# FFN down projections as seven block products, with the token halves normed in the other order

## The diff under test

The down projection becomes one run per FFN over both token halves, as seven block products. The blocks are: token half (2) x chunk of a pair (2) on the left, chunk of a pair x output half (2) on the right. A step is one pair of chunks, or two, in one of four sweeps: three sweeps of 11 steps with 8 tiles each, and a fourth with 5 steps of 8 tiles and one of 4. In sweeps 1 and 2 the right operands are sums: two per step on DVE (`b_sums`), one per step of sweep 2 on GpSimd (`b_diff`). The left sums, four per pair, are all made on GpSimd: two beside sweep 0 (`a_first`), two beside sweep 1 (`a_then`). Each step splits two 128x512 weight pieces and two 128x512 left pieces (before: two and one). Banks are carried over from sweep to sweep; after sweeps 0, 1 and 2 four are copied by ACT and four added or copied by DVE, and four late sums are GpSimd's (`end_pool`). Weights are loaded anew in each sweep: 512, 768, 1024 and 512 KB a step. The four reloads of `h1` are issued behind the loads of steps 2, 3, 5 and 7.

Tokens 512 to 1023 are finished by the third sweep and normed beside the fourth, in the steps that `beside_step` lists; tokens 0 to 511 come last. The recurrence's first projections take the halves in that order too. Some semaphores are merged, and a few tables of the setup move in SBUF.

The core of the diff, new functions in full where the text below speaks of them:

```diff
+LAST_SWEEP = 3 * PAIRS
+STEPS = LAST_SWEEP + (PAIRS + 1) // 2
...
+    def load_down(self, sp, s):
+        F, w, (sweep, j) = self.c.f, self.w_down, sweep_of(s)
+        to = self.piece_of(s)
+        if s < 2:
+            sp.wait_ge(F.w_lo, self.at(F_CHUNKS - 2, 4 if s else 3) + 1)
+        elif s < 4:
+            sp.wait_ge(F.prod, PRODUCTS * (self.i + 1))
+        elif sweep == 0:
+            sp.wait_ge(F.lo, 2 * self.g(s - 4) + 1)
+        elif s < PAIRS + 3:
+            sp.wait_ge(F.lo, 2 * self.g((PAIRS - 2, PAIRS - 1, PAIRS - 1)[s - PAIRS]) + 1)
+        elif sweep < 3:
+            sp.wait_ge(F.lo, 2 * self.g(s - 3) + 1)
+        elif s == LAST_SWEEP:
+            sp.wait_ge(F.lo, 2 * self.g(2 * PAIRS - 1) + 2)
+        else:
+            sp.wait_ge(F.lo, 2 * self.g(LAST_SWEEP - 1 if s == LAST_SWEEP + 1 else s - 2) + 1)
+        if sweep == 0:
+            sp.dma_start(to(0, 2).rearrange("p (c d) -> p c d", c=2), w[j, :, :, half_of(0)].rearrange("c p d -> p c d"))\
+                .then_inc(F.d_in[s % 4], 16)
+        elif sweep == 1:
+            sp.dma_start(to(0, 2), w[j, 0, :, :]).then_inc(F.d_in[(s - PAIRS) % 3], 16)
+            sp.dma_start(to(2, 3), w[j, 1, :, half_of(1)]).then_inc(F.d_in[(s - PAIRS) % 3], 16)
+        elif sweep == 2:
+            sp.dma_start(to(0, 2), w[j, 0, :, :]).then_inc(F.d_in[(s - PAIRS) % 3], 16)
+            sp.dma_start(to(2, 4), w[j, 1, :, :]).then_inc(F.d_in[(s - PAIRS) % 3], 16)
+        else:
+            n = pairs_of(s)
+            sp.dma_start(to(0, n).rearrange("p (c d) -> p c d", c=n), w[j:j + n, 1, :, half_of(1)].rearrange("c p d -> p c d"))\
+                .then_inc(F.d_in[3 * (s % 2)], 16)
...
+    def b_sums(self, dve, s):
+        F, v, to, (sweep, _) = self.c.f, self.nc.vector, self.piece_of(s), sweep_of(s)
+        n = 2 * (2 * PAIRS * self.i + s - PAIRS)
+        if sweep == 1:
+            self.landed(dve, s)
+            v.tensor_tensor(to(1, 2), to(2, 3), to(1, 2), ALU.subtract).then_inc(F.b_sum, 1)
+            dve.wait_ge(F.b_sum, n + 1)
+            v.tensor_tensor(to(0, 1), to(1, 2), to(0, 1), ALU.add).then_inc(F.b_sum, 1)
+        if sweep == 2:
+            self.landed(dve, s)
+            v.tensor_tensor(to(0, 1), to(1, 2), to(0, 1), ALU.subtract).then_inc(F.b_sum, 1)
+            dve.wait_ge(F.b_sum, n + 1)
+            dve.wait_ge(F.b_diff, PAIRS * self.i + s - 2 * PAIRS + 1)
+            v.tensor_tensor(to(1, 2), to(2, 3), to(0, 1), ALU.add).then_inc(F.b_sum, 1)
...
+    def b_diff(self, pool, s):
+        to = self.piece_of(s)
+        self.landed(pool, s)
+        self.nc.gpsimd.tensor_tensor(to(2, 3), to(2, 3), to(3, 4), ALU.subtract).then_inc(self.c.f.b_diff, 1)
...
+    def b_hi(self, act, s):
+        F, (sweep, _) = self.c.f, sweep_of(s)
+        if sweep in (1, 2):
+            act.wait_ge(F.b_sum, 2 * (2 * PAIRS * self.i + s - PAIRS) + 2)
+        else:
+            self.landed(act, s)
+        if s == 0:
+            act.wait_ge(F.prod, self.at(F_CHUNKS - 1, 5) + 1)
+        elif s == 1:
+            act.wait_ge(F.mul, self.nb(PAIRS - 1, 21))
+        else:
+            act.wait_ge(F.step_done, self.g(s - 2) + 1)
+        split_hi(self.nc, self.b_split(self.p.b_hi, s), self.piece_of(s)(0, pairs_of(s))).then_inc(F.hi, 1)
...
+    def b_lo(self, dve, s):
+        F = self.c.f
+        dve.wait_ge(F.hi, 2 * self.g(s) + 1)
+        split_lo(self.nc, self.b_split(self.p.b_lo, s), self.piece_of(s)(0, pairs_of(s)), self.b_split(self.p.b_hi, s))\
+            .then_inc(F.lo, 1)
...
+    def left(self, s):
+        g, (sweep, j) = self.p, sweep_of(s)
+        if sweep == 0:
+            return ((slice(0, 2), g.h0[:, j:odd_place(j) + 1:odd_place(j) - j, :]),)
+        if sweep == 1:
+            return (slice(0, 1), g.h0[:, j:j + 1, :]), (slice(1, 2), g.s3[:, j % 2:j % 2 + 1, :])
+        if sweep == 2:
+            return ((slice(0, 2), g.h1[:, 2 * j:2 * j + 2, :]),)
+        return ((slice(0, pairs_of(s)), g.h0[:, odd_place(j):odd_place(j) + pairs_of(s), :]),)
...
+    def a_hi(self, act, s):
+        F, (sweep, j) = self.c.f, sweep_of(s)
+        if s == 0:
+            act.wait_ge(F.w_lo, PRODUCTS * (self.i + 1))
+        elif s == 1:
+            act.wait_ge(F.prod, PRODUCTS * (self.i + 1))
+        else:
+            act.wait_ge(F.step_done, self.g(s - 2) + 1)
+        if sweep == 0:
+            act.wait_ge(F.mul, self.nb(j, 21))
+        elif sweep == 1:
+            act.wait_ge(F.a_s34, 2 * (PAIRS * self.i + j) + 1)
+        elif sweep == 3:
+            act.wait_ge(F.a_s34, 2 * (PAIRS * self.i + j + pairs_of(s)))
+        for x, src in self.left(s):
+            last = split_hi(self.nc, self.p.a_hi[s % 2][:, x, :], src)
+        last.then_inc(F.hi, 1)
...
+    def a_lo(self, dve, s):
+        F = self.c.f
+        dve.wait_ge(F.hi, 2 * self.g(s) + 2)
+        for x, src in self.left(s):
+            last = split_lo(self.nc, self.a_los(s)[:, x, :], src, self.p.a_hi[s % 2][:, x, :])
+        last.then_inc(F.lo, 1)
...
+    def a_first(self, pool, j):
+        F, p, n = self.c.f, self.p, PAIRS * self.i + j + 1
+        batch = [f0 <= 2 * j < f1 for f0, f1 in H1_BATCHES].index(True)
+        pool.wait_ge(F.raw_in[batch], 16 * (PAIRS + 1) * (self.i + 1))
+        self.nc.gpsimd.tensor_tensor(p.h1[:, 2 * j, :], p.h1[:, 2 * j, :], p.h1[:, 2 * j + 1, :], ALU.add).then_inc(F.a_s12, 1)
+        pool.wait_ge(F.a_s12, 2 * n - 1)
+        pool.wait_ge(F.lo, 2 * self.g(j) + 2)
+        self.nc.gpsimd.tensor_tensor(p.h0[:, j, :], p.h1[:, 2 * j, :], p.h0[:, j, :], ALU.subtract).then_inc(F.a_s12, 1)
...
+    def a_then(self, pool, j):
+        F, p, n, odd = self.c.f, self.p, PAIRS * self.i + j + 1, odd_place(j)
+        pool.wait_ge(F.a_s12, 2 * n)
+        if j >= 2:
+            pool.wait_ge(F.lo, 2 * self.g(PAIRS + j - 2) + 2)
+        else:
+            pool.wait_ge(F.spilled[12 if j == 0 else 22], 16 * self.np(PAIRS - 1))
+        self.nc.gpsimd.tensor_tensor(p.s3[:, j % 2, :], p.h1[:, 2 * j + 1, :], p.h0[:, j, :], ALU.subtract).then_inc(F.a_s34, 1)
+        self.nc.gpsimd.tensor_tensor(p.h0[:, odd, :], p.h0[:, odd, :], p.h0[:, j, :], ALU.subtract).then_inc(F.a_s34, 1)
...
+    def pool_down(self, pool):
+        for j in range(PAIRS):
+            self.a_first(pool, j)
+        for j in range(PAIRS):
+            self.a_then(pool, j)
+        for j in range(PAIRS):
+            self.b_diff(pool, 2 * PAIRS + j)
...
+    def end_dve(self, dve, sweep, t):
+        F, v, x = self.c.f, self.nc.vector, self.c.ps[:, self.X_BANK[t], :]
+        if sweep == 3:
+            self.bank_ready(dve, 3, t)
+            v.tensor_copy(self.row(4 + t, 1), x).then_inc(F.e_dve, 1)
+            return
+        self.bank_ready(dve, sweep, 4 + t)
+        if sweep == 1:
+            v.tensor_copy(self.row(t, 0), x).then_inc(F.e_dve, 1)
+        else:
+            dve.wait_ge(F.e_act, 12 * self.i + 4 * (sweep // 2) + t + 1)
+            to = self.row(4 + t, 0) if sweep == 0 else self.row(t, 1)
+            v.tensor_tensor(to, to, x, ALU.add).then_inc(F.e_dve, 1)
...
+    def end_pool(self, pool, t):
+        F, to = self.c.f, self.row(t, 0)
+        pool.wait_ge(F.e_act, 12 * self.i + 8 + t + 1)
+        pool.wait_ge(F.e_dve, 16 * self.i + 4 + t + 1)
+        self.nc.gpsimd.tensor_tensor(to, to, self.p.side[:, t, :], ALU.add).then_inc(F.e_pool, 1)
...
+    def act_down(self, act, beside):
+        for s in range(STEPS):
+            self.b_hi(act, s)
+            self.a_hi(act, s)
+            if s in (PAIRS, 2 * PAIRS, LAST_SWEEP):
+                for t in range(4):
+                    self.end_act(act, s // PAIRS - 1, t)
+            beside(s)
...
+    def dve_down(self, dve, beside):
+        for s in range(STEPS):
+            self.b_sums(dve, s)
+            self.b_lo(dve, s)
+            self.a_lo(dve, s)
+            if s == 0:
+                self.dve_last(dve)
+            if s in (PAIRS, 2 * PAIRS, LAST_SWEEP):
+                for t in range(4):
+                    self.end_dve(dve, s // PAIRS - 1, t)
+            beside(s)
...
+    def down_step(self, pe, s):
+        F, (sweep, j) = self.c.f, sweep_of(s)
+        pe.wait_ge(F.lo, 2 * self.g(s) + 2)
+        first, final = s in (0, PAIRS, 2 * PAIRS, LAST_SWEEP), s in (PAIRS - 1, 2 * PAIRS - 1, LAST_SWEEP - 1, STEPS - 1)
+        if sweep < 3:
+            for t in range(4):
+                if s == 0:
+                    self.bank_free(pe, self.Y_BANK[t])
+                elif first:
+                    pe.wait_ge(F.e_act, 12 * self.i + 4 * (sweep - 1) + t + 1)
+                last = self.down_tile(pe, s, self.Y_BANK[t], t, 1, first and sweep < 2, final, sweep == 2)
+                if final:
+                    last.then_inc(F.bank_done, 1)
+        for t in range(4):
+            if s == 0:
+                self.bank_free(pe, self.X_BANK[t])
+            elif first:
+                pe.wait_ge(F.e_dve, 16 * self.i + 4 * (sweep - 1) + t + 1)
```

(36 more changed lines are left out.)

529 lines of the change are left out of this document (223 added, 306 removed).

## The computation

```python
def _swiglu(x, w_gate, w_up, w_down):
    return (jax.nn.silu(x @ w_gate) * (x @ w_up)) @ w_down

def _half_ffn(h, pre_g, w_gate, w_up, w_down, post_g):
    y = _swiglu(_rmsnorm(h, pre_g), w_gate, w_up, w_down)
    return h + FFN_RES_WEIGHT * _rmsnorm(y, post_g)
```

## Where the time went without the edit

| what | value |
|---|---|
| time, median of 3 runs | 2338.47 us (2338.25 to 2340.61) |
| the profiled execution's span | 2338.5 us |
| mean granted clock of TensorE | 0.982 |
| PE busy | 2213.7 us (95%) |
| DVE, ACT, POOL busy | 1235.4, 954.5, 325.1 us |
| DMA | 209.48 MB, mean 90 GB/s |

### Its profile

How to read it: one execution, slowest core, us unless ns; L and a number is a source line. 1 busy time by engine, 2 the same in 40 slices (tenths; PEclk the granted TensorE clock), 3 DMA queues, 4 the chain that set the end, 5 groups by cost and what they waited for, 6 DMA issues and landing times.

```text
span 2338.5 us, 26128 instructions
## 1 busy us (share of the span) xinstructions
PE 2213.7 (95%) x10101; PEld 1836.6 (79%) x10101; DVE 1235.4 (53%) x1604; ACT 954.5 (41%) x1529; POOL 325.1 (14%) x369
## 2 busy tenths in 40 slices
...
DMA packets 198597, 209.48 MB, mean 90 GB/s; under 512 B 22278, under 2 KB 159563, under 8 KB 198475
## 3 DMA queue, kind: packets, MB, share of 16 engines
...
## 4 chain that ended last, share of the span: by engine, by line
PE 87%; DVE 6%; ACT 2%; POOL 2%; issue 2%; DMA 1%; POOLq 0%; SPq 0%; ACTq 0%; DVEq 0%
PE ps L88 28%; PE ps L90 28%; PE ps L89 28%; PE ps L1987 1%; PE ps L1955 1%; PE ps L357 1%; POOL a_rot L1872 1%; ACT a_probs L1931 1%; DVE entry_y L342 1%; DVE a_s L1921 1%; DVE a_pt L98 0%; DVE ff_t L98 0%; ACT entry_squares L282 0%; DVE w_lo L98 0%; POOL entry_x L325 0%
## 5 line engine op out<-in xcount | busy, mean ns | idle before, releaser
L98 DVE TENSOR_TENSOR w_lo<-w_raw,w_hi 128x1024 fp32r<-128x1024 f32 (+3 forms) x169 | 204.0, 1210 | 266.8 <-ACT w_hi L94 266.5
L88 PE MATMUL ps<-ff_t,ff_w_hi 128*128 128x512 f32 x704 | 274.9, 390 | 14.5 <-DVE ff_t L98 14.3
L98 DVE TENSOR_TENSOR ff_w_lo<-ff_raw,ff_w_hi 128x512 fp32r<-128x512 f32 x264 | 182.8, 694 | 191.5 <-ACT ff_w_hi L94 191.3
L90 PE MATMUL ps<-ff_t,ff_w_lo 128*128 128x512 f32 x704 | 274.6, 390 | 0.0
L89 PE MATMUL ps<-ff_t,ff_w_hi 128*128 128x512 f32 x704 | 274.6, 390 | 0.0
L88 PE MATMUL ps<-w_hi,ff_hs 128*128 128x512 f32 x672 | 261.9, 390 | 6.4 <-DVE ff_hs L98 6.4
L89 PE MATMUL ps<-w_lo,ff_hs 128*128 128x512 f32 x672 | 261.5, 389 | 0.0
L90 PE MATMUL ps<-w_hi,ff_hs 128*128 128x512 f32 x672 | 261.4, 389 | 0.0
L94 ACT ACTIVATE w_hi<-w_raw 128x1024 fp32r<-128x1024 f32 (+3 forms) x169 | 170.1, 1009 | 185.1 <-PE ps L90 164.8
L94 ACT ACTIVATE ff_w_hi<-ff_raw 128x512 fp32r<-128x512 f32 x264 | 165.0, 628 | 184.5 <-PE ps L90 178.9
L88 PE MATMUL ps<-ff_b,ff_w_hi 128*128 128x512 f32 x528 | 207.9, 394 | 9.9 <-issue 8.3
...
## 6 DMA issues: line engine op xcount, KB each, us to landing
w_raw<-in_ffn_w_down_dram SPq DMA_DIRECT2D x88, 512.0 KB, 3.6
ff_raw<-in_ffn_w_gate_dram SPq DMA_DIRECT2D x44, 512.0 KB, 3.9
ff_raw<-in_ffn_w_up_dram SPq DMA_DIRECT2D x44, 512.0 KB, 3.9
w_raw<-in_w_in_dram SPq DMA_DIRECT2D x32, 512.0 KB, 4.0
w_raw<-in_w_out_dram SPq DMA_DIRECT2D x24, 512.0 KB, 4.4
...
ff_h<-spill_scratch SPq DMA_DIRECT2D x4, 2048.0 KB, 9.8
entry_x<-in_x_dram SPq DMA_DIRECT2D x8, 512.0 KB, 6.9
```

Of the source, the lines that this page charges most:

```text
L88: pe.matmul(out, lh, rh, start=start, stop=False, skip_group_check=go_on)
L90: return pe.matmul(out, ll, rh, start=False, stop=stop, skip_group_check=go_on)
L98: return nc.vector.tensor_tensor(lo, src, as_f32(hi), ALU.subtract)
```

## Expected

PE's own work was taken as the bound, 0.227 us a matmul. Savings of 59.8 and 6.4 us, less the new stops and later exits, summed to -12.9 against 2338.5: 2326 us, range 2299 to 2344.

## On the chip

Run time went down by 0.6%.

Median 2325.3 us (2323.7 to 2327.4) against 2338.4 (2335.4 to 2340.6): ratio 0.994, 95% interval 0.9926 to 0.9954. The forecast was 2326. The profiled execution has a span of 2322.2 us, 16.3 less than before, while the medians differ by 13.1. In the runs here that list both, a run's time is 1.8 us above its span with the changed kernel and 2.1 with the kernel before. So the span of 2338.5 from which the forecast was counted is that of a run of about 2340.6, the longest of its four, and that it equals the median was chance; the span of 2322.2 is that of a run of 2324.0, under its median.

What follows compares the result with a forecast made beforehand.

Steps and rivals of the forecast that it cites:

- Saved matmuls, tails: Down projection: 924 matmuls instead of 1056 per FFN, -59.8 us; the waits at the four tails go, -6.4 us.
- POOL against DVE, and the loop of a step: Two-input SBUF instructions on POOL and DVE don't overlap; a sweep 1 step takes 6.02 us against PE's 5.44.
- Rival 1: Sweeps 1 and 2: POOL's sums fall into DVE's gaps, without their cost there; 2309 us, chance 0.22.
- rival 2: POOL's second sum isn't covered by ACT's rounding, sweep 1's loop 7.0 us, sweep 0's chain 5.5; 2348 us, chance 0.12.
- Sweep 1's entry: POOL's four sums make 0.6 us between steps 10 and 11; DVE's bank additions before step 12's sums 2.9, per FFN.
- Turn to sweep 2: DVE's four copies in the loop make it 1.9 us late per FFN, +3.8 us.
- Sweep 2: One POOL sum a step goes between two DVE instructions, steps 5.92 us, +7.0 us; the norm's loads +1.4 us.
- Sweep 3: Steps 34 to 38: norm work and POOL's order delay DVE's low parts, stopping PE before step 37; +12.3 us (4 to 20).
- The clock behind the stop: Second FFN, sweep 3: a lower clock makes a projection of 24 take 7.20 us instead of 5.44, 1.7 us.
- Rival 3: Stops of 2 to 3 us at the sweeps' turns also lower the clock, 1.7 us each, 10 more; 2336 us, chance 0.16.
- Exit of the first FFN: Tile 4's chain begins later; PE waits 4.9 us before its turn, then 1.7 of clock; +6.6 us (0 to 9).
- End of the second: Program's end: 12.5 us from the last matmul to the last addition, 4.9 more than before, taken as +5.0 (2 to 7).

Runs made afterwards that it cites:

- e6: Changed kernel, but POOL's left sums (`a_then`, from pair 2) and weight differences (`b_diff`) start once both weight sums of the step before are done; 2320.1 us.
- e2: As e1, with the sums of `a_first` and `b_diff` on 1 column as well, so no longer a true FFN; 2298.0 us.
- e1: Changed kernel, but POOL's two `a_then` sums work on 1 column instead of 512, so no longer a true FFN; 2310.8 us.
- e8: Changed kernel, but the norm's four residual tiles are loaded behind the weight loads of steps 13 to 16 instead of at step 26; 2328.7 us.
- e4: Changed kernel, but in sweep 3 POOL computes the next tile's 1/rms pair before the residual addition of the tile before; 2320.1 us.
- e5: As e4, but in sweep 3 POOL makes all 1/rms pairs of a round, first and second norm, ahead of its residual addition; 2319.8 us.
- e9: Changed kernel, but DVE makes all four residual additions of sweep 3 and POOL only its pairs; 2317.7 us.
- e7: On top of e6, DVE makes the second `a_then` sum, behind sweep 0's low parts (the last two in sweep 2); 2313.0 us.
- e3: Changed kernel, but from step 12 on DVE makes the next step's weight sums ahead of the current step's low parts; 2326.8 us.

## Looking back

### Why the prediction was right, step by step

- **Saved matmuls, tails**: right; the tails' other small gaps gave 1.0 more than the 6.4 of the earlier trace rows.
- **POOL against DVE, and the loop of a step**: right in mechanism, place and size, 5.86 for 6.02. The cost of a sum between two DVE instructions, 1.0, is 0.97 here (1.66 less 0.69); the 0.1 for the second sum isn't there. Rival 1 (POOL's sums fall into gaps) came true only with e6's release, which the kernel doesn't have, and only in sweep 2; rival 2's second sum is hidden, as forecast.
- **Sweep 1's entry**: mis-sized. 0.6 was forecast before step 11 and it is 2.05: I counted POOL's sums as a queue of POOL's own, and not that each of the three low parts of step 11 pays one hand-over. Step 11 was 2.1 late for 2.9, and steps 12 to 18 gave 2.9 per FFN for 4.6. Steps 19 to 21 gave 2.5 that I didn't have: there sweep 2's first weight differences already fall between DVE's low parts (those listed from 585.50, 591.48 and 597.46 take 1.78, 1.78 and 2.32).
- **Turn to sweep 2**: right size, wrong reason. I put 1.9 on DVE's four copies; with them in place and POOL's sums gone e2 shows 0.3. It is POOL's weight differences: in e1, without the left sums, the turn is as late as ever, and step 21 before it is late already (0.5 and 0.3), so no lead is left that would cover the copies.
- **Sweep 2**: the loop is 5.91 as forecast, and POOL's sum falls where forecast, between two low parts (POOL, then DVE):

```profile
638.54 2.31 POOL L952 TENSOR_TENSOR d_raw<-d_raw 128x512 f32<-128x512 f32 x1 [3.61 <-DMA d_raw<-in_ffn_w_down_dram]
```

```profile
638.47 1.23 DVE L98 TENSOR_TENSOR d_b_lo<-ff_raw,d_b_hi 128x1024 fp32r<-128x1024 f32 x1 [1.13 <-ACT d_b_hi L94]
639.61 2.32 DVE L98 TENSOR_TENSOR d_a_lo<-ff_h,d_a_hi 128x1024 fp32r<-128x1024 f32 x1
```

  Steps of 5.9 or more are four in the first FFN (26 to 29) and three in the second (26, 28, 29), not nine, and no separate 0.7 for the norm's loads shows (e2, e8). The load of 1 MB, issued at 633.81, let POOL go at 638.54: 4.7 us, where I had taken 5.2; loads in sweep 2 that met no others took 4.4 to 4.9. ACT's rounding began at 637.37, so POOL began just late enough to miss it, and the step is the 5.9 of my sum. The estimate of 4.4 us by the Trainium skill's rule (SBUF — State Buffer, The DMA setup-cost knee) is nearer to this load than my 5.2. By it the stage would have been +4.4 us (1.5 per FFN, and 1.4 for the norm's loads) where I had +8.4; measured is +5.9, between the two.
- **Sweep 3**: right in place and cause of the stop before step 37 in both FFNs. Of its causes e4 shows the order in the second FFN; in the first, e4 and e5 show that the order and the exclusion each suffice, and e9, which removes both, leaves a stop of 0.45. That the stage's 11.6 is so near 12.3 is luck in part: the wait of 1.3 for DVE at tile 2's turn isn't there, and the 1.7 of clock that I had put into the second FFN came in the first (24 matmuls took 7.08 at a clock of 0.77), where I had none.
- **The clock behind the stop**: right as a price, wrong in the place. In the changed kernel's second FFN it did not fall, in e7's same place it did (stretch, five engines' busy time, granted clock, DMA share, GB/s; the changed kernel, then e7):

```profile
2298.26:2303.83 5.57, 5.57 (x24) 4.61 (x25) 2.29 (x3) 0.00 (x0) 0.00 (x0) 1.00 0.64 215
```

```profile
2282.70:2291.00 8.30, 8.30 (x25) 6.56 (x26) 2.28 (x3) 0.00 (x0) 0.00 (x0) 0.65 0.54 194
```

  The stops are 3.53 and 3.57. The traces of all these kernels have 16 stops of 2.3 to 3.7 before step 37; behind 15 of them the clock was 0.62 to 0.77 and the 24 matmuls took 7.1 to 8.5. What made the one different is open.
- **Rival 3** (the clock also falls at the sweeps' turns): not in this execution. Behind all six stops of 1.5 to 2.0 before steps 11, 12 and 23 the clock was 1.00. In the traces together it was 0.75 or 0.76 behind 8 of 44 such stops (1.4 to 2.8), in e1, e3 and e9 twice each. So the rival's price is real now and then, and here it was luck that none was paid.
- **Exit of the first FFN**: 4.9 for 6.6. The wait before tile 4's turn is 2.48 instead of 4.9 (DVE is through 9.7 us after x_of's start, not 12.0), the clock's 1.8 came, and 0.6 is a longer wait before x_of.
- **End of the second**: 12.5 us from the last matmul to the last addition, as forecast.
- **The sum**: -13.1 by the medians for -12.9, hit in part by luck, since terms were off both ways: before step 11 +2.9 and steps 19 to 21 +4.9, against -1.6 at step 11, -3.4 in steps 12 to 18, -2.5 in sweep 2 and -1.7 at the exit. The two traces add up to -16.3, 3.4 more, as they are of a long execution and a short one. Of the 3.4, 1.3 is in the rest of the program, and 1.7 is the clock that stayed up in the second FFN, behind a stop that cost it in nearly all other traces.
